# Top-k in four parts beside the next tile's z, mixer reordered, norm factors applied later

## What was changed

- Top-k is done in four parts of two heads. Part 0 stands at the end of the tile's own step, parts 1 to 3 in the next step, among the first z chunks of the next tile. The gather waits for each part at its first pick, and no pick is handled in the tile's own step; only 8 fetches are issued there.
- In the first step `next z` computes chunks 0 and 4 to 7; chunks 1 to 3 are computed in the second step. Chunk 4 moves behind the first key scores. Weights get another place (`scores[:, 0]`).
- The norm factors are no longer applied ahead of the transposes: they scale z, the key scores and the copy of h2 as ScalarE takes them out of PSUM or copies them.
- The mixer's order is diff, mla, dil (before: diff, dil, mla). The pace is laid out anew, from 0 to 120 picks (before: 20 to 111).
- Small loads are issued later, and the layer constants are loaded once for both layers.

```diff
-    PE_LAG, ACT_LAG, POOL_LEAD = 2, 1, 5
+    PE_LAG, ACT_LAG, POOL_LEAD = 2, 1, SLOTS
...
-    AHEAD = 20
+    PARTS = 4
+    PART = PICKS // PARTS
     PACE_BY_POINT = (
-        ("in", 2), ("lam", 1), ("z0", 3), ("z1", 3), ("z2", 3), ("z3", 3), ("latent", 2), ("latent2", 2),
-        ("z4", 1), ("z5", 2), ("cT", 1), ("diff", 4), ("z6", 1), ("gate", 3), ("gate2", 2), ("z7", 1), ("dil", 6),
-        ("diffT", 2), ("pv diff", 2), ("mla", 1), ("dilT", 1), ("pv dil", 2), ("mlaT", 2), ("pv mla", 2), ("mixed", 4),
-        ("mixed2", 2), ("mixT", 1), ("proj0", 3), ("proj1", 5), ("ffn", 2), ("ffn2", 2), ("h2T", 1), ("peerq0", 3),
-        ("keys0", 4), ("peerq1", 1), ("keys1", 1), ("top0", 2), ("top1", 2), ("pairs0", 2), ("pairs1", 2),
-        ("onehot", 2),
+        ("in", 2), ("lam", 1), ("1top", 2), ("z0", 2), ("1pairs", 1), ("1onehot", 2), ("z1", 2), ("2top", 2), ("z2", 3),
+        ("2pairs", 0), ("2onehot", 3), ("z3", 2), ("3top", 1), ("3pairs", 3), ("z4", 1), ("3onehot", 2),
+        ("latent", 1), ("latent2", 1), ("lamb", 1), ("z5", 4), ("cT", 1), ("diff", 5), ("mlaR", 1), ("gate", 1), ("z6", 4),
+        ("mlaT", 1), ("mla", 2), ("z7", 5), ("dil", 4), ("diffT", 3), ("pv diff", 2), ("mlaP", 2), ("pv mla", 2), ("dilT", 2),
+        ("pv dil", 2), ("mixed", 3), ("mixed2", 2), ("mixT", 1), ("proj0", 8), ("proj1", 8), ("ffn", 2), ("h2T", 1),
+        ("peerq0", 8), ("keys0", 3), ("peerq1", 3), ("keys1", 2), ("top", 2), ("pairs", 2), ("onehot", 2),
     )
...
         for c in range(NW):
-            jobs += ([] if z_kept else [("z", c)]) + BETWEEN.get(c, [])
+            jobs += ([("z", c)] if c in z_here(z_kept) else []) + BETWEEN.get(c, [])
+        jobs += [("qkT", "dil")] + turn("diff") + turn("mla") + turn("dil")
         if both:
             jobs += [("next hT", 0), ("next hT", 1)]
-        jobs += [("qkT", "dil")] + more(0) + turn("diff")
-        jobs += [("mlaT", 0), ("mlaT", 1)] + more(1) + turn("dil") + turn("mla") + more(2, 3)
-        jobs += [("mixT", 0), ("mixT", 1)] + more(4) + [("h2T", 0), ("h2T", 1)]
+        jobs += more(0) + [("mixT", 0), ("mixT", 1), ("h2T", 0), ("h2T", 1)]
         for j in range(2):
             jobs += [("peerq", j), ("keys", 2 * j), ("keys", 2 * j + 1)]
             if j == 0:
-                jobs += more(*range(5, NW))
+                jobs += more(4, 5, 6, 7)
         return jobs
+
+    def z_here(z_kept):
+        return (1, 2, 3) if z_kept else range(NW)
...
-                        own.go(A.activation(wide[:, t, :], x[:, t, :], ACT.Copy, scale=rstd[:, 0:1]), h_ready)
...
-                                own.go(A.activation(z[:, c * WC:(c + 1) * WC], take("z", c)[:, 0:WC], ACT.Copy), s_emptied)
+                                factor = rstd[:, NEXT:NEXT + 1] if z_kept else rstd[:, 0:1]
+                                own.go(A.activation(z[:, c * WC:(c + 1) * WC], take("z", c)[:, 0:WC], ACT.Copy, scale=factor), s_emptied)
...
-                    own.link(V.tensor_copy(signal[:, 2:3], sumsq[:, 0:1]), x_ready)
+                        own.link(V.tensor_tensor(wide[:, t, cols], x[:, t, cols], ffn_gain[:, cols], ALU.mult), h2_ready)
...
-                    own.link(V.scalar_tensor_tensor(wide[:, t, :], x[:, t, :], stat("ffn"), ffn_gain, ALU.mult, ALU.mult), h2_ready)
...
+                    def later_parts():
+                        if gat:
+                            for part in range(1, PARTS):
+                                top_k_part(that, part, part, lambda point: at(f"{part}{point}"))
...
-                    at("z1")
+                    later_parts()
...
+                    top_k_part(this, 0, parts_before + 1, at)
+                    if gat:
+                        dot_until(that, PICKS)
+                        add_pe_sums()
...
                         for p in range(fetched_picks.get(tile, 0), last):
+                            if p % PART == 0:
+                                pool.wait_ge(experts_ready, p // PART if tile == that else parts_before + 1)
                             fetch_u(tile, p)
...
-                        pool.wait_ge(s_filled, S_AT["peerq", 1] + 1)
-                    pool.wait_ge(experts_ready, 1)
-                    fetch_until(this, AHEAD + POOL_LEAD)
+                        pool.wait_ge(s_filled, S_AT["next z", NW - 1] + 1)
+                    fetch_until(this, POOL_LEAD)
```

More of the change, by code:

```diff
@@ L207, in bass_hybrid_trunk_peer @@
         places = [ring[:, i, :] for i in range(RING)] + [flat_rows[:, i * KC * WC:(i + 1) * KC * WC] for i in range(SPARE)]
+        places.append(scores[:, 0, :])
         squares = scores[:, 1, 0:D]
@@ L240, in bass_hybrid_trunk_peer @@
         x_loaded = [ctx.enter_context(nc.semaphore(f"x_loaded{i}")) for i in range(T)]
-        place_loaded = [ctx.enter_context(nc.semaphore(f"place_loaded{i}")) for i in range(RING + SPARE)]
+        place_loaded = [ctx.enter_context(nc.semaphore(f"place_loaded{i}")) for i in range(RING + SPARE + 1)]
         const_made = ctx.enter_context(nc.semaphore("const_made"))
@@ L396, in wait_z @@
                 def wait_z(eng, c):
-                    if not z_kept:
-                        eng.wait_ge(s_emptied, S_AT["z", c] + 1)
+                    here = [i for i in z_here(z_kept) if i <= c]
+                    if here:
+                        eng.wait_ge(s_emptied, S_AT["z", here[-1]] + 1)
                 def chunk_place(c):
                     if both:
-                        place = c if c < NW + 2 else c - NW - 2 if c < NW + 6 else c - 6
-                        return place, 16 if c < NW + 2 else 32
+                        if c < NW + 2:
+                            return c, 16
+                        return {2: (0, 32), 3: (RING + SPARE, 16), 4: (NW, 32), 5: (NW + 1, 32), 6: (0, 48), 7: (RING + SPARE, 32)}[c - NW]
+                    if z_kept and c < NW:
+                        return c, 16
                     first = NW if z_kept else 0
-                    return c % RING, 16 * (loads_before(layer, t) + (c - first) // RING + 1)
+                    return c % RING, 16 * (loads_before(layer, t, c % RING) + (c - first) // RING + 1)
                 def wait_used(sp, c):
@@ L449, in sync_program @@
                             load(c)
-                        for c in range(2):
-                            wait_used(sp, c)
-                            load(NW + 2 + c)
+                        sp.wait_ge(s_filled, S_AT["turn", "diff", t] + 1)
+                        load(NW + 3)
                         load_ffn_gain()
[L454 to L457, removed]
+                        wait_used(sp, 0)
+                        load(NW + 2)
+                        for c in range(4):
                             wait_used(sp, NW + c)
-                            load(NW + 6 + c)
+                            load(NW + 4 + c)
                         for i in range(1, T):
@@ L462, in sync_program @@
                     else:
-                        for c in range((NW if z_kept else 0) + RING, NW + 4):
-                            wait_used(sp, c - RING)
-                            load(c)
+                        if z_kept:
+                            for c in z_here(z_kept):
+                                wait_used(sp, c)
+                                load(NW + c)
+                        else:
+                            for c in range(RING, NW + 4):
+                                wait_used(sp, c - RING)
+                                load(c)
                         load_ffn_gain()
@@ L470, in sync_program @@
                     if nxt:
[L472 to L475, removed]
+                        if both:
+                            wait_used(sp, NW + 6)
+                            sp.dma_start(chunk_at(0, NW), chunk_source(NW, nxt[0])).then_inc(place_loaded[0], 16)
+                        else:
+                            for place in range(RING):
+                                wait_used(sp, NW + 4 + place)
+                                sp.dma_start(chunk_at(place, place), chunk_source(place, nxt[0])).then_inc(place_loaded[place], 16)
                 def scalar_program(act):
@@ L517, in at, with exp_gates, exp_later_gates @@
                         if gat:
-                            weigh_until(that, PACE[point] - ACT_LAG)
+                            weigh_until(that, max(0, PACE[point] - ACT_LAG))
+                    def exp_gates(tile, part, n):
+                        act.wait_ge(shifted, n)
+                        gates = gate[:, tile % T, part * (PH // PARTS):(part + 1) * (PH // PARTS), :]
+                        own.go(A.activation(gates, gates, ACT.Exp), gates_exped)
+                    def exp_later_gates(part):
+                        if gat:
+                            at(f"{part}pairs")
+                            exp_gates(that, part, part)
                     if not pre:
@@ L629, in scalar_program @@
                     exps("diff")
-                    if both:
-                        act.wait_ge(next_rstd, 1)
```

(143 more changed lines are left out.)

312 lines of the change are left out of this document (107 added, 205 removed).

## The program it belongs to

```python
for l in range(DEPTH):
    h = _rmsnorm(x, norm_mix[l])
    z = h @ w_in[l]                      # 1024 x 2464
    ...                                  # oa diff attention, ob latent attention, oc gating, od dilated attention
    x = x + jnp.concatenate([oa, ob, oc, od], axis=-1) @ w_out[l]
    x = x + _peer(_rmsnorm(x, norm_ffn[l]), peer_w_q[l], peer_sub_keys[l], peer_u[l], peer_v[l])
return _rmsnorm(x, final_norm)

def chunk(xc):                           # _peer, 128 tokens at a time
    q = (xc @ w_q).reshape(PEER_CHUNK, PEER_HEADS, 2, half)
    s = jnp.einsum('thce,cne->thcn', q, sub_keys)
    sv, si = lax.top_k(s, PEER_TOPK)     # 16 of 128 keys, for both halves
    cand = sv[:, :, 0, :, None] + sv[:, :, 1, None, :]
    ...
    top, pos = lax.top_k(cand, PEER_TOPK)  # cand and its indices flattened to 256
    eidx = jnp.take_along_axis(cidx, pos, axis=-1)
    g = jax.nn.softmax(top, axis=-1)
    a = jax.nn.gelu(jnp.einsum('td,thkd->thk', xc, exp_u[eidx]))
    return jnp.einsum('thk,thkd->td', g * a, exp_v[eidx])
```

## The kernel as it stood

| | before |
|---|---|
| median of 3 runs | 1655.85 us (1652.91 to 1661.69) |
| profiled execution, its time / its span | 1653.65 / 1651.8 us |
| TensorE matmul busy | 1330.7 us (81%) |
| VectorE busy | 966.3 us (58%) |
| ScalarE busy | 635.2 us (38%) |
| GpSimd busy | 971.9 us (59%) |
| software DMA queue (gather) | 536.94 MB, 82.3% of 16 engines' span |
| other DMA of weights and inputs, queue q1 | 69.14 MB, 12.1% |
| all DMA | 609.44 MB, mean 369 GB/s |

### One profiled run, no edit

The page is one execution under the profiler, slowest core; times in us unless marked ns, Lnnn a source line. Parts: engine busy times, 40 slices in busy tenths (PEclk is TensorE's granted clock), DMA queues, the critical chain, the costliest instruction groups (busy, mean ns, idle before and its releaser), DMA issues. The chain is left out here.

```text
span 1651.8 us, 15427 instructions
## 1 busy us (share of the span) xinstructions
PE 1330.7 (81%) x4028; PEld 668.4 (40%) x4028; DVE 966.3 (58%) x2547; ACT 635.2 (38%) x2016; POOL 971.9 (59%) x1030
## 2 busy tenths in 40 slices
PE   5887778789977679988996779978998787777776
PEld 4666223355632235444552235535563332222222
DVE  1527855745594955456576684564559695444444
ACT  2521334544343343445333343444434343333332
POOL 0001777647666666556666567554756777777772
PEclk9999899889999899989999899998999899999999
DMA  9152999979999999999999999998999999999996
GB/s 333 57 191 76 399 409 409 388 293 392 404 397 407 409 383 397 400 407 369 402 402 402 409 381 395 398 407 316 393 405 398 399 409 411 409 409 409 409 409 265
DMA packets 209926, 609.44 MB, mean 369 GB/s; under 512 B 18352, under 2 KB 76976, under 8 KB 209840
## 3 DMA queue, kind: packets, MB, share of 16 engines
q0 software_dynamic: 147456, 536.94, 82.3%
q1 hardware_dynamic: 60112, 69.14, 12.1%
q10 hardware_dynamic: 2272, 2.39, 0.5%
HBM read 607.34 MB, written 1.05 MB: 368 GB/s over the span
## 5 line engine op out<-in xcount | busy, mean ns | idle before, releaser
L721 PE MATMUL pe_sum<-rows_uv,diag 128*128 128x512 f32 x2048 | 990.7, 624 | 255.3 <-DMA rows_uv<-in_experts_v,expert 141.2
L970 DVE SCALAR_TENSOR_TENSOR rows_uv<-rows_uv,h_bank 128x1024 f32<-128x1024 f32 x512 | 607.9, 1219 | 277.3 <-DMA rows_uv<-in_experts_u,expert 260.1
L1310 POOL DMA_INDIRECT rows_uv<-in_experts_u,expert x512 | 483.6, 945 | 417.5 <-DVE expert L1289 158.4
L721 PEld LDWEIGHTS pe_sum<-rows_uv,diag 128*128 128x128 f32 x2048 | 377.3, 196 | 820.9 <-issue 604.8
L1321 POOL DMA_INDIRECT rows_uv<-in_experts_v,expert x512 | 487.8, 953 | 234.4 <-issue 124.9
L496 ACT ACTIVATE gelus<-dots 128x1 f32<-128x1 f32 x512 | 102.1, 199 | 570.8 <-DVE rows_uv L970 567.6
L507 ACT ACTIVATE diag<-id_sb,weights 128x128 f32<-128x128 f32 x512 | 205.6, 402 | 27.9 <-PE pe_sum L721 11.7
L501 ACT ACTIVATE weights<-gelus,gate 128x1 f32<-128x1 f32 x512 | 150.7, 294 | 16.6
L833 PE MATMUL s_bank<-ring,hT 128*128 128x308 f32 x320 | 88.8, 433 | 1.6 <-ACT hT L554 1.6
L833 PEld LDWEIGHTS s_bank<-ring,hT 128*128 128x128 f32 x320 | 62.5, 196 | 30.6 <-issue 11.5
L595 ACT ACTIVATE z<-s_bank 128x308 f32<-128x308 f32 x24 | 10.2, 424 | 115.1 <-PE s_bank L833 115.1
(11 more groups left out here) (176 smaller groups left out, 819.1 us busy)
## 6 DMA issues: line engine op xcount, KB each, us to landing
ring<-in_w_in SPq DMA_DIRECT2D x20, 1232.0 KB, 25.4
ring<-in_w_out SPq DMA_DIRECT2D x14, 1024.0 KB, 17.1
ring<-in_w_q SPq DMA_DIRECT2D x14, 1024.0 KB, 26.4
rows_uv<-in_experts_u,expert POOLq DMA_INDIRECT x512, 10.8
rows_uv<-in_experts_v,expert POOLq DMA_INDIRECT x512, 10.9
rows_uv<-in_w_in SPq DMA_DIRECT2D x4, 1232.0 KB, 13.7
rows_uv<-in_w_out SPq DMA_DIRECT2D x2, 1024.0 KB, 13.4
z<-in_ffn_gains SPq DMA_DIRECT2D x4, 512.0 KB, 7.5
```

The lines of the kernel that those rows point to most:

```text
L721: last = nc.tensor.matmul(pe_sum[c][:, :], diag[:, i % DIAGS, :], rows_uv[:, 1, p % SLOTS, c * CH:(c + 1) * CH], start=(p == PE_SLOTS[0]), ...
L970: V.scalar_tensor_tensor(rows_uv[:, 0, b, :], rows_uv[:, 0, b, :], 1.0, h2_bank[:, :], ALU.mult, ALU.mult, accum_out=dots[:, p:p + 1]).the ...
L1310: G.indirect_dma_start(rows_uv[:, 0, b, :], None, experts_u, bass.IndirectOffsetOnAxis(ap=expert[:, tile % T, p:p + 1], axis=0)).then_inc( ...
```

## On the chip

Faster: a run takes 1.1% less time than it did.

The kernel after takes 1637.2 us (median of 4 runs, 1635.92 to 1638.86) against 1654.71 us before on the same chip (median of 4); the ratio is 0.9887 with a 95% interval of 0.9856 to 0.9918. Run again beside the experiments it took 1636.78 us, ratio 0.9902 (0.9876 to 0.9928).

A forecast was written before the change was run, and what follows sets the result against it. The prediction took the row gather, at 410 GB/s of DMA, to bound the kernel. From 1656 us it took 27 us for the earlier start and 13 us from the dips, giving 1616 us, range 1592 to 1642.

The forecast's parts named there:

- What bounds it: Whole kernel: the row gather bounds it, DMA engines moving 410 GB/s in undisturbed stretches, whatever the compute engines do.
- The start: Ahead of the first gather: shorter top-k, fewer z chunks and later norm factors save 27 us; first gather at 132 us.
- Ahead of top-k: First step before top-k: z chunks leaving or moved save 8 us, later norm factors about 4 us and 3 us.
- From there to the first gather: Top-k to first gather: a quarter takes some 14 us instead of the half's 25.5 us, so 12 us less.
- the earlier start was counted in full: Start of the gather: its 27 us entered the sum whole, as time won where the DMA engines stand idle.
- 13 us back from the dips: Dips within the gather: the new pace gives projection and query weights more picks before they are needed, 13 us back.
- about 38 us: Dips after the start, over the span: time lost in all against 410 GB/s.
- The later parts of top-k fit beside the gather: Three later top-k parts: fit beside the gather, with 1219 ns VectorE dot work per pick against two rows' 2.56 us each.
- The feared starving of the gather: Strongest way to slower: three top-k quarters and three z chunks cost 13 us in each of three stages, 1668 us; slower 0.04.

## Review

### Why the prediction was wrong

The kernel went from 1654.71 to 1637.2 us, a gain of 17.5 us; the forecast was 1616 us, a gain of about 40 us. The main cause of the measured gain is that the first expert row is gathered at 136.6 us instead of 159.6 us, 23.0 us earlier. It is shown by putting that start back alone: with GpSimd held up before its first gather the start came 29.6 us later and the span was 26.1 us longer, and the kernel then took 1661.91 us against 1651.89 us for before. The gain is not more because 4.2 MB of weights that used to move ahead of the gather now move in it, and because the new pace let the gather run dry almost as much as the old one.

- **What bounds it: right.** The gather keeps the DMA engines at 395 GB/s before and 396 after, over 1458.0 and 1466.5 us, up to 410 GB/s where nothing disturbs it; compute counts only as far as it starts or holds up the gather. The Trainium skill ("DMA: Bandwidth & Descriptors", Bandwidth, Measured) lists 425 GB/s for a 16 MB transfer with one core streaming; this case's 410 GB/s, also one core, comes near it. The same page's note on the limits ("Where 436 GB/s comes from") has about 358 GB/s bind from HBM, a core's share when both cores of the domain stream; the 410 GB/s of these windows, with one core, exceed it, so the measurement decides.
- **The start, forecast 27 us, measured 23.0 us: right in its mechanism, 4 us too large.** Ahead of top-k 15 us were forecast, from z chunks that leave and norm factors put later, and 12.9 us came. From there to the first gather 12 us were forecast and 10.1 us came: the quarter of top-k took 14.3 us where the half had taken 25.5 us, which is 11.2 us, and the gather was let go by the second tile's z chunks 4 to 7, which ended at 136.27 us, so that it started 2.2 us behind the expert numbers instead of 1.2 us. Of the 2 us missing ahead of top-k, TensorE's clock is the likely cause; no run takes it apart. Before, the second tile's transposes and z chunks stood among the mixer's heads; after, they stand behind them, and TensorE waited 3.28 us for a rotation on VectorE. Its granted clock was 0.50 (1.2 GHz of 2.4) from 64 to 78 us and 0.61 from 78 to 89 us, and eight matmuls on the values took 1.94 us instead of 1.08 us. Before, the clock was at 0.50 only from 66 to 72 us.
- **The step that failed: the earlier start was counted in full, microsecond for microsecond.** That all bytes still have to move, and that time is won where the DMA engines stand idle, was right; but the sum did not ask how much less would have moved by the earlier start. It was 21.9 MB instead of 26.1 MB: with z deferred, three ring places stay occupied, and the next output projection's four chunks are no longer loaded in the first step. 4.2 MB at 396 GB/s are 10.6 us. Shown by itself: the kernel before with only these four loads put behind the first gathered row was 10 us slower (ratio 1.0061, interval 1.0041 to 1.0081). And with the three deferred z chunks computed in the first step again, and three of the four weight chunks loaded there, the gather started 10.3 us later than in the kernel after, but the span was only 5.1 us longer.
- **The second step that failed: 13 us back from the dips, because projections and query weights get more picks; some 4 us came.** Over the whole gather the rate rose only from 395 to 396 GB/s. The step had the dips in the wrong place: the two that it names, 248 and 224 GB/s at 360 and 1140 us, lay in the mixer, ahead of the projection. In the same places of the program 357 and 297 GB/s are left, and a new dip of 327 GB/s came at 1040 us. The new pace (how many picks are handled at each named point) gives the points of projections and query weights 24 picks instead of 11 (`proj0`, `proj1`, `peerq0`), and the mixer 49 instead of 43 (`latent` to `mixed2`). That the pace is the cause is shown by moving 11 picks from the former to the latter: the ratio to before became 0.9811 (0.9772 to 0.985), and the gather took 1453.7 instead of 1466.5 us, 12.8 us less. The estimate under this step was low as well: "about 38 us" lost to dips over the span holds for the deep ones at most; 1458.0 us at 395 GB/s against 410 are 53 us.
- **The later parts of top-k fit beside the gather: right.** VectorE is 97% busy from 160 to 220 us and the rate stays between 401 and 411 GB/s. The feared starving of the gather by these parts did not come.
- **The tail, not in the forecast:** from the last gather of u to the end 31.1 us instead of 34.2 us, 3.1 us, of which 2.2 us are rows that now move before that point.

In sum: 23.0 earlier, less 10.6 for the weights, plus 4.3 for the rate, plus 0.9 in the tail is 17.6 us, the difference of the two spans (1651.8 and 1634.2 us). The 4.3 us are what is left over when the other terms are known, so the sum closes by construction; the 10.6 us were also measured alone. Open is why, where z was not deferred, the bytes gave back 5.5 us and not the 8.0 us of 3.15 MB: the rate behind the start was 395 GB/s there and 396 in the kernel after, and no run takes this apart.

### What to carry to other kernels

Where a transfer-bound phase follows a phase that is not, as in this kernel, the gain of starting it earlier is the time moved less the bytes that no longer fit ahead of it; both are read from one table of windows, cut at the first and last transfer. When work is deferred, ask which buffers it keeps occupied and which preloads those held up. A fixed pace that interleaves two streams must be laid out by the length of each handoff round against the time of the picks in it: count both from the timeline at the points where an engine waits longest, before giving picks to one point at the cost of another. And before a dip is put down to a point of the program, look up in the timeline which instructions run in it, since after a change the same time is another place.

### What the runs showed of the hardware

- TensorE's clock fell to half in the first step of the kernel after, after TensorE had waited 3.28 us up to 62.21 us, and the small matmuls of the mixer's values took 1.94 us for 8 instead of 1.08 us. The windows of that step (length, PE, PEld, DVE, ACT and POOL busy, PEclk, DMA share, GB/s):

```profile
42.50:62.00 19.50, 14.41 (x70) 9.83 (x68) 12.86 (x52) 11.24 (x38) 0.00 (x0) 1.00 0.07 23
62.00:64.00 2.00, 0.95 (x6) 0.74 (x8) 0.16 (x2) 0.66 (x2) 0.00 (x0) 0.69 0.00 0
64.00:78.00 14.00, 11.76 (x56) 10.42 (x56) 6.50 (x26) 3.44 (x11) 0.00 (x0) 0.50 0.23 76
78.00:89.00 11.00, 8.23 (x23) 5.43 (x22) 3.88 (x17) 5.38 (x23) 0.00 (x0) 0.61 0.12 48
```

  The Trainium skill ("TensorE: Matmul & The Clock Gate", Part 1: The HAM clock gate) says that the clock runs at half rate after the engine was idle; the trace agrees, as the fall follows a wait. With three more z chunks behind the mixer's heads the same wait stood ahead of them (3.30 us), and there 64 matmuls took 18.74 us where 16 had taken 6.90 us: 48 more cost 11.84 us, less than three times the 4.31 us of a chunk at full clock.
- GpSimd filled 128x8192 floats with zeros in 7.0 us (four in 27.87 us).
- With top-k beside the gather and VectorE 97% busy, the gather ran at 401 to 411 GB/s (160 to 220 us): no loss of rate is seen from VectorE's load as such.
